# The low parts of the gate weights of the attention, made by VectorE at the end of each step instead of by GpSimd

## Chip, cores and metric

One NeuronCore of one Trainium2 chip runs the whole program. The metric is device time in microseconds (us) of one execution; three executions of the kernel before are given, and one execution was recorded by the hardware profiler.

## What is computed

Two transformer blocks of two layers each, on 256 tokens of width 1024, in float32. The change touches the second block alone. In it a layer is: feed-forward, mixer, feed-forward. Of the mixer the reference says:

```
qa, ka, va, qb_, kb, vb, qc, kc, vc, gate_logits = jnp.split(h @ w_in[l], split_points, axis=-1)
y_a = mixer_a(...)     # 8 heads, full attention, rotary
y_b = mixer_b(...)     # 8 heads, window with bias and a sink
y_c = mixer_c(...)     # 4 heads, two maps each: p[0] - lam * p[1], with bias
ys = jnp.stack([y_a, y_b, y_c], axis=2)
branches = jnp.einsum('bsnw,nwd->bsnd', ys, w_branch[l])
gates = jax.nn.sigmoid(gate_logits.reshape(b, s, N_BRANCH, D_MODEL))
merged = jnp.sum(gates * branches, axis=2)
x = x + merged @ w_out[l]
```

So a layer has 8 + 8 + 8 = 24 maps of attention scores (256 x 256 each), and gate logits of 3 x 1024 columns, which are 24 blocks of 128 columns ("gates" below, numbered 0 to 23).

## The kernel before

**Weights.** All weights come from memory as units of 128 x 1024 float32 through four slots: SyncE's queue loads a unit into `raw[s]`, ScalarE copies it, rounded, to `w_hi[s]` (`split_hi`, L450), and a third engine writes the remainder `raw - w_hi` to `w_lo[s]`. That is VectorE in most of the program (`split_lo`, L465, the instruction at L471) and GpSimd in the gates of the second block (`pool_split_lo`, L459, the instruction at L463). TensorE multiplies with both parts (three matmuls for each pair of blocks, `three`, L483). `lo_ready[s]` tells TensorE that a unit can be used and SyncE that `raw[s]` can be loaded again.

**Steps of the attention.** In the second block the 24 maps are worked through in steps i, written out in Python by three functions that keep the same i (`pe_attention`, L1694, `act_attention`, L1761, `dve_attention`, L1804); there is no scheduler, and each engine runs its list in order and waits on semaphores. Maps 0 to 7 are of kind a, 8 to 15 of kind b, 16 to 23 of kind c. In step i

- TensorE computes, if i is even, the scores of maps i and i + 1 (L1708), then the four transposes ("turn") of map i - 1 (L1725; for kind c of the odd maps alone), then, if i is odd, the values of maps i - 3 and i - 2 of kinds a and b (L1751), or of map i - 2 of kind c (L1740), then gate i + 3, 24 matmuls (L483);
- ScalarE copies the turned map i - 1 to SBUF (L1769, which also waits for the values of two maps before), reads a value (L1779 or L1776), makes the exponentials of map i (L1790, two instructions; for kind b a third at L1793), and then for gate i + 2 the tanh (L1691) and `w_hi` of the unit that takes that slot next (`act_gate`, L1688, and L457);
- VectorE scales the probabilities of map i - 1 (L1814 to L1819; for the odd maps of kind c also the difference of the two maps, L1825), then adds the bias to the scores of map i (kinds b and c, L1840) and takes their maximum (L1845 or L1847, for kind b also L1849), and in odd steps writes a low part of a value (L1856).

`gates_at(E, i - 1)` (L1673) gives gate i + 2 for i = 1 to 21. Gates 0 to 2 are computed before the steps, while VectorE works on the rotary embedding (`ROPE_GATES`, L169). In steps 21 to 25 units of the branches take the place of gates on TensorE.

**GpSimd** runs beside the steps with a list of its own: in each layer the low parts of all 24 gates' slots in the order of the gates, each as soon as ScalarE's `w_hi` is there, then those of four branch units and eight additions (`pool_branches`, L2224). It computes the gates' part in a loop at L2675:

```
for g in range(GATES):
    pool_split_lo(E, E.mid(5, g))
pool_branches(E)
```

The unit split for gate g is the one that TensorE uses in gate g + 4, four steps later.

Of the kernel before, what the change touches and what calls it, by code (L numbers as in the profile page):

```python
# [166 lines left out]
GATES = N_BRANCH * KT  # L167
HEAD_BANKS = (((5, 6, 7, 0), (6, 7, 1, 4)), ((6, 7, 5, 4),))
ROPE_GATES = 3  # L169
# [70 lines left out]
def build(nc, x_t, mem_t, w_full, finals, consts, params, out_t):  # L240

    stack = ExitStack()
    with stack:
# [162 lines left out]
        def p2(E, name, a=0, n=1):  # L406
            at = AT_SECOND + E.l * N_SECOND + SECOND_COLS[name][0] + a
            return param[:, at:at + n]

        def heads(ap, n=4):  # L410
            return ap.rearrange("p (h t) -> p h t", h=n)

        def tile_cut(t):
            return slice(t * TOK, (t + 1) * TOK)
# [50 lines left out]
        def split_lo(E, u, it=0):  # L465

            if not E.more(u):
                return
            s = u % SLOTS
            dve.wait_ge(hi_ready[s], E.turn(u) + 2 + it)  # L470
            nc.vector.tensor_tensor(w_lo[s], raw[s][:, :], w_hi[s].bitcast(F32), ALU.subtract).then_inc(lo_ready[s], 1)  # L471
# [1196 lines left out]
        def attention_tiles(E):  # L1668
            return (probs1, probs_t1, stat1) if E.block == 0 else (probs2, probs_t2, stat2)
# [3 lines left out]
        def gates_at(E, step):  # L1673
            g = ROPE_GATES + step
            return [g] if E.block == 1 and ROPE_GATES <= g < GATES else []

        def branches_at(E, step):

            m = ROPE_GATES + step - GATES
            return [m] if E.block == 1 and m >= 0 else []  # L1680
# [123 lines left out]
        def dve_attention(E, maps):  # L1804
            probs, probs_t, stat = attention_tiles(E)
            for i in range(len(maps) + 4):
                if 1 <= i <= len(maps):
                    m = maps[i - 1]
                    n = i - 1
                    st = stat[:, n % 3, :]  # L1810
                    dve.wait_ge(sems["s_exp"], E.after("s_exp", 2 * n + 2))
                    if m["kind"] == "b":
                        dve.wait_ge(sems["s_sinkexp"], E.after("s_sinkexp", m["biased"] + 1))
                        nc.vector.tensor_tensor(st[:, 4:6], st[:, 4:6], st[:, 8:10], ALU.add).then_inc(sems["s_sinksum"], 1)  # L1814
                        dve.wait_ge(sems["s_sinksum"], E.after("s_sinksum", m["biased"] + 1))
                    nc.vector.reciprocal(st[:, 6:8], st[:, 4:6]).then_inc(sems["s_rec"], 1)
                    dve.wait_ge(sems["s_rec"], E.after("s_rec", n + 1))
                    for t in range(TT):
                        nc.vector.tensor_scalar(probs[:, n % 3, tile_cut(t)], probs[:, n % 3, tile_cut(t)],  # L1819
                                                st[:, 6 + t:7 + t], None, ALU.mult).then_inc(sems["s_p"], 1)  # L1820
                    if m["kind"] == "c" and n % 2:
                        if m["head"] == HEADS:
                            dve.wait_ge(sems["lam"], E.after("lam", 3))
                        dve.wait_ge(sems["s_p"], E.after("s_p", 2 * n + 2))
                        nc.vector.scalar_tensor_tensor(out=probs[:, n % 3, :], in0=probs[:, n % 3, :], scalar=lam[:, 3:4],  # L1825
                                                       in1=probs[:, (n - 1) % 3, :], op0=ALU.mult,
                                                       op1=ALU.add).then_inc(sems["s_diff"], 1)
                if i < len(maps):
                    m = maps[i]
                    st = stat[:, i % 3, :]  # L1830
                    scores = bank[4 + i % 2][:, :]
                    dve.wait_ge(sems["s_ps"], E.after("s_ps", i + 1))
                    if m["kind"] in "bc":
                        if i >= 3 and maps[i - 3]["use"] is not None:
                            dve.wait_ge(sems["pt_ps"], E.after("pt_ps", maps[i - 3]["use"] + 1))
                        elif i >= 3:
                            dve.wait_ge(sems["s_diff"], E.after("s_diff", maps[i - 3]["head"] - HEADS + 1))
                        for t in range(TT):
                            at = (1 - t) * P
                            nc.vector.tensor_tensor(probs[:, i % 3, tile_cut(t)], bias[:, m["head"], at:at + TOK],  # L1840
                                                    scores[:, tile_cut(t)], ALU.add).then_inc(sems["s_bias"], 1)
                        scores = probs[:, i % 3, :]
                        dve.wait_ge(sems["s_bias"], E.after("s_bias", 2 * m["biased"] + 2))
                    if m["kind"] != "b":
                        nc.vector.tensor_reduce(st[:, 2:4], heads(scores, TT), AX_X, ALU.max, negate=True).then_inc(sems["s_neg"], 1)  # L1845
                    else:
                        nc.vector.tensor_reduce(st[:, 0:2], heads(scores, TT), AX_X, ALU.max).then_inc(sems["s_max"], 1)  # L1847
                        dve.wait_ge(sems["s_max"], E.after("s_max", m["biased"] + 1))
                        nc.vector.tensor_scalar(st[:, 2:4], st[:, 0:2], p2(E, "sink", m["head"]), -1.0, ALU.max,  # L1849
                                                ALU.mult).then_inc(sems["s_neg"], 1)  # L1850
                if i >= 4 and maps[i - 4]["use"] is not None:
                    m = maps[i - 4]
                    u = m["use"]
                    if m["kind"] in "ab" and u % 2:
                        dve.wait_ge(sems["y_hi"], E.after("y_hi", u // 2 + 1))
                        nc.vector.tensor_tensor(y_lo[:, u // 2, :], bank[(u // 2) % 2][:, 0:TOK],  # L1856
                                                y_hi[:, u // 2, :].bitcast(F32), ALU.subtract).then_inc(sems["y_lo"], 1)
                for m in branches_at(E, i - 1):
                    if m <= SLOTS:
                        dve_gated(E, m)  # L1860
# [781 lines left out]
        @block.gpsimd  # L2642
        def _(pool):
            E = Place()
            for part in ("x_loaded", "x_rest_loaded"):
                pool.wait_ge(sems[part], 16)
                pool.sem_inc(sems["h_ready"], 2)
            pool.wait_ge(sems["mem_loaded"], 16)
            for b in range(KT):
                if b == 0:  # L2650
                    nc.gpsimd.tensor_tensor(mem_sum[:, :], mem[:, 0, :], mem[:, 0, :], ALU.mult).then_inc(sems["mem_sq"], 1)
                    continue
                sq = bias_mem[:, b % 2 * TOK:(b % 2 + 1) * TOK]
                nc.gpsimd.tensor_tensor(sq, mem[:, b, :], mem[:, b, :], ALU.mult).then_inc(sems["mem_sq"], 1)
                pool.wait_ge(sems["mem_sq"], 2 * b)
                nc.gpsimd.tensor_tensor(mem_sum[:, :], mem_sum[:, :], sq, ALU.add).then_inc(sems["mem_sq"], 1)
            for r in range(2):
                pool.wait_ge(sems["mem_sq"], 15 + r)
                other = slice((1 - r) * SB_DIM, (2 - r) * SB_DIM)
                nc.gpsimd.memset(sb_k[other, r:SB_HEADS:2, :], 0.0).then_inc(sems["mem_sq"], 1)  # L2660
            pool.wait_ge(sems["mem_sq"], 17)
            nc.gpsimd.memset(sb_v[:, :, :, SB_DIM:2 * SB_DIM].rearrange("p t q d -> p (t q) d"), 0.0).then_inc(sems["mem_sq"], 1)
            pool.wait_ge(sems["mem_sq"], 18)
            for E.l in range(DEPTH):
                pool_gdn(E)
                pool.wait_ge(sems["pads"], E.after("pads", 2))
                pool_stick(E)
            pool.wait_ge(sems["const_loaded"], 16)
            pool.wait_ge(sems["bias_loaded"], 16 * BIAS_PIECES)
            for hd in range(HEADS):  # L2670
                nc.gpsimd.tensor_tensor(bias[:, hd, :], bias[:, hd, :], c("window"), ALU.add).then_inc(sems["bias_window"], 1)
            E.block = 1
            for E.l in range(DEPTH):
                pool_pads(E)
                for g in range(GATES):  # L2675
                    pool_split_lo(E, E.mid(5, g))
                pool_branches(E)

# [158 lines left out]
```

## Time and profile before

| what | value |
|---|---|
| three executions | 2519.49, 2513.41, 2519.65 us; median 2519.49 us |
| the profiled execution | 2518.29 us, its span from first to last instruction 2516.5 us |
| busy: TensorE, VectorE, ScalarE, GpSimd | 2479.6, 1531.5, 1346.9, 255.5 us |
| attention of the first of the two layers, scores of map 0 to the end of the last branch unit of the steps | 1562.67 to 1677.89 us |
| mean granted clock of TensorE | 0.999 |

How to read it: the profiled execution took 1.8 us more than its span, and lies 1.2 us under the median of the three. TensorE is busy for nearly the whole span, so what the other engines do costs time only where TensorE waits for it. The profile's line numbers are those of the program before.

### The profile page before, as it was taken

The numbers are of one execution on the slowest core, as the hardware profiler recorded it, in microseconds if no ns is written. First come the engines' busy times: TensorE is split into PE (matmuls) and PEld (weight loads), VectorE is DVE, ScalarE is ACT, GpSimd is POOL, SyncE is SP. The second block draws the span as 40 slices with busy tenths as digits, with TensorE's granted clock in tenths as the row PEclk, the third lists the DMA queues.
The fourth block names the chain that finished last, engine by engine and source line by source line (L and its number), as shares of the span: only waits on it lengthen the run. The fifth ranks groups of instructions, "written<-read, shape, count | busy, mean of one in ns | idle before, by whom it ended". The sixth has DMA issues, their size and how long they took to land.

```text
span 2516.5 us, 47973 instructions
## 1 busy us (share of the span) xinstructions
PE 2479.6 (99%) x19246; PEld 2312.7 (92%) x19246; DVE 1531.5 (61%) x2036; ACT 1346.9 (54%) x2077; POOL 255.5 (10%) x164
## 2 busy tenths in 40 slices
PE   9999999999999999999999999999999999999998
PEld 8989998999999999899989989799989988888997
DVE  5658756565565774656656556566555655567654
ACT  5447555544544664655555445665445445565543
POOL 0200220000000002100100001460000000354000
PEclk9999999999999999999999999999999999999999
DMA  6655414465655552348656555345555655434654
GB/s 235 207 186 172 136 67 160 143 197 195 198 198 193 168 166 70 126 142 228 205 178 202 194 177 161 110 145 187 188 189 186 195 193 168 135 111 167 201 188 139
DMA packets 118382, 428.10 MB, mean 170 GB/s; under 512 B 13164, under 2 KB 14956, under 8 KB 117804
## 3 DMA queue, kind: packets, MB, share of 16 engines
q1 hardware_dynamic: 117696, 424.82, 51.8%
q8 instruction: 150, 2.46, 0.4%
q10 hardware_dynamic: 492, 0.46, 0.1%
q14 instruction: 44, 0.36, 0.0%
HBM read 423.79 MB, written 1.44 MB: 169 GB/s over the span
## 4 chain that ended last, share of the span: by engine, by line
PE 92%; DVE 4%; ACT 2%; issue 1%; DMA 0%; ACTq 0%; SPq 0%; DVEq 0%; POOLq 0%
PE bank L483 41%; PE bank L694 39%; PE bank L503 2%; PE bank L1004 2%; PE bank L1708 1%; PE bank L1104 1%; DVE lo_slots L471 1%; PE bank L633 1%; PE bank L1725 1%; PE bank L1751 1%; PE bank L1895 1%; PE bank L1871 1%; DVE rope_mem L2108 1%; ACT hi_slots L457 0%; ACT probs L1790 0%
## 5 line engine op out<-in xcount | busy, mean ns | idle before, releaser
L471 DVE TENSOR_TENSOR lo_slots<-raw,hi_slots 128x1024 fp32r<-128x1024 f32 x732 | 901.1, 1237 | 696.3 <-ACT hi_slots L457 695.9
L457 ACT ACTIVATE hi_slots<-raw 128x1024 fp32r<-128x1024 f32 x788 | 830.7, 1058 | 737.2 <-PE bank L694 453.0
L694 PE MATMUL bank<-x_hi_room,hi_slots 128*128 128x256 f32 x2816 | 786.0, 279 | 1.7 <-DVE x_lo_room L663 1.2
L694 PE MATMUL bank<-x_lo_room,hi_slots 128*128 128x256 f32 x2816 | 784.1, 278 | 0.0
L694 PE MATMUL bank<-x_hi_room,lo_slots 128*128 128x256 f32 x2816 | 784.0, 278 | 0.0
L694 PEld LDWEIGHTS bank<-x_lo_room,hi_slots 128*128 128x128 f32 x2816 | 534.4, 190 | 0.1
L694 PEld LDWEIGHTS bank<-x_hi_room,hi_slots 128*128 128x128 f32 x2816 | 529.7, 188 | 3.9 <-issue 3.6
L694 PEld LDWEIGHTS bank<-x_hi_room,lo_slots 128*128 128x128 f32 x2816 | 530.0, 188 | 0.0
L483 PE MATMUL bank<-x_hi_room,hi_slots 128*128 128x256 f32 x1152 | 327.7, 285 | 1.9 <-DVE x_lo_room L663 1.4
L483 PE MATMUL bank<-x_lo_room,hi_slots 128*128 128x256 f32 x1152 | 319.7, 278 | 0.0
L483 PE MATMUL bank<-x_hi_room,lo_slots 128*128 128x256 f32 x1152 | 319.6, 277 | 0.0
L483 PE MATMUL bank<-hi_slots,hid_hi 128*128 128x512 f32 x704 | 274.4, 390 | 0.0
L483 PE MATMUL bank<-hi_slots,hid_lo 128*128 128x512 f32 x704 | 273.9, 389 | 0.0
L483 PE MATMUL bank<-lo_slots,hid_hi 128*128 128x512 f32 x704 | 273.9, 389 | 0.0
L483 PEld LDWEIGHTS bank<-x_hi_room,hi_slots 128*128 128x128 f32 x1152 | 217.5, 189 | 12.4 <-issue 10.6
L483 PEld LDWEIGHTS bank<-x_lo_room,hi_slots 128*128 128x128 f32 x1152 | 216.9, 188 | 1.2 <-issue 1.0
L483 PEld LDWEIGHTS bank<-x_hi_room,lo_slots 128*128 128x128 f32 x1152 | 216.9, 188 | 0.0
L483 PEld LDWEIGHTS bank<-hi_slots,hid_lo 128*128 128x128 f32 x704 | 132.2, 188 | 27.4
L483 PEld LDWEIGHTS bank<-hi_slots,hid_hi 128*128 128x128 f32 x704 | 132.2, 188 | 27.2
L483 PEld LDWEIGHTS bank<-lo_slots,hid_hi 128*128 128x128 f32 x704 | 132.2, 188 | 27.0
L463 POOL TENSOR_TENSOR lo_slots<-raw,hi_slots 128x1024 fp32r<-128x1024 f32 x56 | 135.8, 2426 | 183.5 <-ACT hi_slots L457 183.5
L1481 POOL TENSOR_TENSOR level<-gdn_sq,const 128x256 f32<-128x256 f32 x24 | 24.3, 1024 | 785.6 <-DVE gdn_sq L1422 776.5
(336 smaller groups left out, 3125.0 us busy)
## 6 DMA issues: line engine op xcount, KB each, us to landing
raw<-w_full SPq DMA_DIRECT2D x792, 512.0 KB, 4.1
bias_mem<-bias_rows SPq DMA_DIRECT2D x8, 288.0 KB, 6.4
mem<-mem_t SPq DMA_DIRECT2D x2, 1024.0 KB, 8.4
const<-consts SPq DMA_DIRECT2D x1, 1664.0 KB, 8.8
h<-x_t SPq DMA_DIRECT2D x2, 512.0 KB, 7.8
final<-finals SPq DMA_DIRECT2D x2, 512.0 KB, 6.4
out_t<-h SPq DMA_DIRECT2D x4, 256.0 KB, 2.7
bias_rows<-junk ACTq DMA_DIRECT2D x1, 384.0 KB
```

What stands on the lines that cost most here:

```text
L457: nc.scalar.activation(w_hi[s], raw[s][:, :], ACT.Copy).then_inc(hi_ready[s], 1)
L463: nc.gpsimd.tensor_tensor(w_lo[s], raw[s][:, :], w_hi[s].bitcast(F32), ALU.subtract).then_inc(lo_ready[s], 1)
L471: nc.vector.tensor_tensor(w_lo[s], raw[s][:, :], w_hi[s].bitcast(F32), ALU.subtract).then_inc(lo_ready[s], 1)
L483: mm = nc.tensor.matmul(out, lhsT=a, rhs=b, start=start and n == 0, stop=stop and n == len(passes) - 1)
L503: nc.tensor.matmul(out, lhsT=x[:, r, cut], rhs=w[:, two, row], start=r + n == 0, stop=r == KT - 1 and n == 2)
L633: return nc.tensor.transpose(turned(banks, k)[:, t * P:(t + 1) * P], src[:, t, k * P:(k + 1) * P], c("ident"))
L694: mm = nc.tensor.matmul(out, lhsT=w[:, part], rhs=x[:, k, :], start=k == 0 and b % 2 == 0 and n == 0, stop=k == KT - 1 and b % 2 == 1 and ...
L1004: nc.tensor.matmul(out, lhsT=x[:, k, cut], rhs=w[:, s:s + 2, row], start=k + i == 0, stop=last and i == 2)
L1104: mm = nc.tensor.matmul(out[rows, chunk_rows(hd)], lhsT=left[rows, chunk_rows(hd)], rhs=right(rows, hd), start=True, stop=True)
L1708: mm = nc.tensor.matmul(bank[4 + r][:, tile_cut(t)], lhsT=m["q"][:, t * P:(t + 1) * P], rhs=m["k"], start=True, stop=True)
L1725: mm = nc.tensor.transpose(bank[6 + u % 2][:, at:at + P], src[:, t * TOK + kt * P:t * TOK + kt * P + P], c("ident"))
L1751: mm = nc.tensor.matmul(bank[pair % 2][rows, 0:TOK], lhsT=vab[:, 2 * kt + (m["kind"] == "b"), at:at + HEAD_DIM], rhs=probs_t[:, r, tile_cu ...
```

## The change

```
@@ dve_attention
                         nc.vector.tensor_tensor(y_lo[:, u // 2, :], bank[(u // 2) % 2][:, 0:TOK],
                                                 y_hi[:, u // 2, :].bitcast(F32), ALU.subtract).then_inc(sems["y_lo"], 1)
+                for g in gates_at(E, i - 1):
+                    split_lo(E, E.mid(5, g))
                 for m in branches_at(E, i - 1):
                     if m <= SLOTS:
                         dve_gated(E, m)
@@ gpsimd
                 pool_pads(E)
-                for g in range(GATES):
+                for g in range(ROPE_GATES):
                     pool_split_lo(E, E.mid(5, g))
                 pool_branches(E)
```

In each of the two layers 21 low parts (gates 3 to 23) leave GpSimd and become the last thing but one that VectorE does in steps 1 to 21. The lists of TensorE, ScalarE and SyncE are the same as before.

VectorE's list in an odd step of kind b, before (L1814 is the first instruction of the step, `mem` holds the maxima and sums):

```order
L1814 TENSOR_TENSOR mem<-mem 128x2 [waits s_sinkexp,s_exp]
L1816 RECIPROCAL mem<-mem 128x2 [waits s_sinksum]
L1819 TENSOR_SCALAR probs<-probs,mem 128x256 [waits s_rec]
L1840 TENSOR_TENSOR probs<-bias_mem,bank 128x256 [waits pt_ps,s_ps]
L1847 TENSOR_REDUCE mem<-probs 128x2 [waits s_bias]
L1849 TENSOR_SCALAR mem<-mem,param 128x2 [waits s_max]
L1856 TENSOR_TENSOR y_lo<-bank,y_hi 128x256 [waits y_hi]
```

The next row of that list is L1814 of the next step. The end of an even step of the same kind and the beginning of the step behind it, in the changed kernel:

```order
L1847 TENSOR_REDUCE mem<-probs 128x2 [waits s_bias]
L1849 TENSOR_SCALAR mem<-mem,param 128x2 [waits s_max]
L471 TENSOR_TENSOR lo_slots<-raw,hi_slots 128x1024 [waits hi_ready2]
L1814 TENSOR_TENSOR mem<-mem 128x2 [waits s_sinkexp,s_exp]
L1816 RECIPROCAL mem<-mem 128x2 [waits s_sinksum]
L1819 TENSOR_SCALAR probs<-probs,mem 128x256 [waits s_rec]
```

Between the maximum of map i and the scaling of map i there now stands the low part of a weight unit (L471), and with it a wait for ScalarE's `w_hi` of the same step (`hi_ready`).

GpSimd's list in the first of the two layers, in the changed kernel, from the clearing of the values' pads (L2224) to the first addition of the merge (L2237):

```order
L2224 MEMSET mem 128x4x64 [waits bias_window,rope_sq]
L463 TENSOR_TENSOR lo_slots<-raw,hi_slots 128x1024 [waits hi_ready2]
L463 TENSOR_TENSOR lo_slots<-raw,hi_slots 128x1024 [waits hi_ready3]
L463 TENSOR_TENSOR lo_slots<-raw,hi_slots 128x1024 [waits hi_ready0]
L463 TENSOR_TENSOR lo_slots<-raw,hi_slots 128x1024 [waits hi_ready1]
L2237 TENSOR_TENSOR sig<-sig,merge_t 128x512 [waits bank_free2]
```

Of the rows L463 there are seven (three gates, four branch units; those that read alike are left out here) where there were 28.

## Rows read from the trace of the kernel before

**Rows 1.** Windows: the steps by kind, us, then busy of PE, PEld, DVE, ACT, POOL, clock.

```profile
1597.38:1637.48 40.10, 36.05 (x289) 30.45 (x288) 25.49 (x68) 25.47 (x68) 18.95 (x8) 1.00 0.32 108
1637.48:1662.05 24.57, 24.57 (x197) 22.17 (x196) 15.59 (x43) 16.62 (x43) 14.80 (x6) 1.00 0.35 117
```

**Rows 2.** Waits of TensorE: waited for, us in total, times, longest.

```profile
PE bank L1725 <- DVE probs L1819: 8.5, 10, 1.1
```

**Rows 3.** Timeline, kind a: start, us, engine, line, operation, idle before and releaser.

```profile
1582.82 0.17 DVE L1816 RECIPROCAL mem<-mem 128x2 f32<-128x2 f32 x1 [1.71 <-ACT probs L1790]
1583.69 0.66 PE L1725 MATMUL bank<-const,probs 128*128 128x128 f32 x4
1588.26 2.36 POOL L463 TENSOR_TENSOR lo_slots<-raw,hi_slots 128x1024 fp32r<-128x1024 f32 x1 [1.80 <-ACT hi_slots L457]
1588.32 1.13 PE L1708 MATMUL bank<-qa 64*128 64x256 f32 x8
1589.38 0.66 PE L1725 MATMUL bank<-const,probs 128*128 128x128 f32 x4
1593.15 2.37 POOL L463 TENSOR_TENSOR lo_slots<-raw,hi_slots 128x1024 fp32r<-128x1024 f32 x1 [2.52 <-ACT hi_slots L457]
1597.38 1.13 PE L1708 MATMUL bank<-qb 64*128 64x256 f32 x8
```

**Rows 4.** Timeline, kind b.

```profile
1611.72 0.16 DVE L1814 TENSOR_TENSOR mem<-mem 128x2 f32<-128x2 f32 x1 [1.42 <-ACT mem L1793]
1612.65 0.74 DVE L1840 TENSOR_TENSOR probs<-bias_mem,bank 128x256 f32<-128x256 f32 x2
1612.79 0.66 PE L1725 MATMUL bank<-const,probs 128*128 128x128 f32 x4 [1.02 <-DVE probs L1819]
1614.15 1.16 DVE L1849 TENSOR_SCALAR mem<-mem,param 128x2 f32<-128x2 f32 x1
1614.55 0.60 ACT L1769 ACTIVATE mem<-bank 128x512 f32<-128x512 f32 x1 [1.72 <-PE bank L1751]
1615.34 0.51 ACT L1790 ACTIVATE probs<-probs,mem 128x256 f32<-128x256 f32 x1 [0.19 <-DVE mem L1849]
1617.91 2.38 POOL L463 TENSOR_TENSOR lo_slots<-raw,hi_slots 128x1024 fp32r<-128x1024 f32 x1 [2.63 <-ACT hi_slots L457]
1618.49 0.75 DVE L1840 TENSOR_TENSOR probs<-bias_mem,bank 128x256 f32<-128x256 f32 x2 [0.75 <-PE bank L1708]
1622.93 2.37 POOL L463 TENSOR_TENSOR lo_slots<-raw,hi_slots 128x1024 fp32r<-128x1024 f32 x1 [2.63 <-ACT hi_slots L457]
```

**Rows 5.** Timeline, kind c.

```profile
1653.07 0.17 DVE L1816 RECIPROCAL mem<-mem 128x2 f32<-128x2 f32 x1 [0.83 <-ACT probs L1790]
1653.92 0.75 DVE L1825 SCALAR_TENSOR_TENSOR probs<-probs,mem 128x512 f32<-128x512 f32 x1
1655.14 0.75 DVE L1840 TENSOR_TENSOR probs<-bias_mem,bank 128x256 f32<-128x256 f32 x2 [0.47 <-PE bank L1708]
1657.78 0.17 DVE L1816 RECIPROCAL mem<-mem 128x2 f32<-128x2 f32 x1 [1.16 <-ACT probs L1790]
1659.04 2.40 POOL L463 TENSOR_TENSOR lo_slots<-raw,hi_slots 128x1024 fp32r<-128x1024 f32 x1 [2.12 <-ACT hi_slots L457]
1662.40 2.59 POOL L463 TENSOR_TENSOR lo_slots<-raw,hi_slots 128x1024 fp32r<-128x1024 f32 x1 [0.97 <-ACT hi_slots L457]
```

**Rows 6.** Timeline, VectorE: a low part and the instruction behind it, before the steps.

```profile
1554.64 1.23 DVE L471 TENSOR_TENSOR lo_slots<-raw,hi_slots 128x1024 fp32r<-128x1024 f32 x1
1555.79 0.41 DVE L2126 TENSOR_TENSOR rope_mem<-const,bank 128x256 f32<-128x256 f32 x1
```

**Rows 7.** Windows around the projections behind the feed-forward, columns as in rows 1.

```profile
1488.40:1492.20 3.80, 2.12 (x17) 1.71 (x16) 3.41 (x8) 2.12 (x8) 0.00 (x0) 1.00 0.00 0
2089.60:2093.00 3.40, 1.72 (x14) 1.44 (x14) 2.99 (x8) 1.72 (x7) 0.00 (x0) 0.99 0.02 8
2093.00:2096.40 3.40, 2.89 (x14) 2.52 (x13) 3.40 (x8) 3.40 (x9) 0.00 (x0) 0.51 0.38 112
```

More of the change, by code:

```diff
@@ L1857, in dve_attention @@
                                                 y_hi[:, u // 2, :].bitcast(F32), ALU.subtract).then_inc(sems["y_lo"], 1)
+                for g in gates_at(E, i - 1):
+                    split_lo(E, E.mid(5, g))
                 for m in branches_at(E, i - 1):
@@ L2674, in _ @@
                 pool_pads(E)
-                for g in range(GATES):
+                for g in range(ROPE_GATES):
                     pool_split_lo(E, E.mid(5, g))
```

## The prediction

> **What bounds the kernel now.** I read the busy shares first: TensorE is busy for nearly all of the span, so a change on other engines shows only where it makes TensorE wait, or wait less. Then the windows of the two stretches of steps that the change touches most [rows 1]: the eight steps of kind b take 40.10 us with 36.05 us of TensorE work, so a pair of steps (even and odd) takes 10.03 us, of which 1.0 us is waiting; six steps of kind c take 24.57 us, all of it busy, 8.19 us a pair. A pair of kind a is the distance of two scores of even maps, 1597.38 - 1588.32 = 9.06 us [rows 3], without a wait. The waits of TensorE name what is missing in kind b: ten times the scaled probabilities of VectorE, 8.5 us in all [rows 2].
>
> Last I read VectorE, ScalarE and GpSimd in time through one pair of each kind [rows 3 to 5]. The reader should see a chain through a step: VectorE scales map i - 1 and takes the maximum of map i; ScalarE makes the exponentials and then tanh and `w_hi`; GpSimd starts its low part at once when `w_hi` is there. VectorE meanwhile has gone on with step i + 1 as soon as the exponentials were there. GpSimd's start of L463 in these rows is therefore the moment at which the semaphore `hi_ready` is seen, and that is what VectorE will wait for now.
>
> **What the change moves.** GpSimd loses 42 low parts (21 in each of two layers), VectorE gets them. Work alone would not matter: VectorE was busy 25.49 of 40.10 us in kind b [rows 1], and 8 low parts add 8 x 1.15 = 9.2 us, which fits. 1.15 us is the distance from a low part to the next instruction of VectorE [rows 6]; GpSimd needed some 2.4. TensorE needs the unit four steps later, so that the low part itself has time, and the reload of `raw` likewise.
>
> What matters is the wait. At the end of step i VectorE now waits for the `w_hi` that ScalarE makes last in its step i. Behind that wait on VectorE's queue stands the scaling of map i, which TensorE needs for the turn in step i + 1, and behind that the maximum of map i + 1, which ScalarE needs for its exponentials. Before, exponentials, tanh and `w_hi` of step i ran beside VectorE's step i + 1; now VectorE, ScalarE and the low part follow each other in a ring, and a step lasts as long as once around it. I add up the ring from the rows, from VectorE's first instruction of a step to that of the next.
>
> *Kind a, odd step.* First instruction 1582.82, GpSimd's start 1588.26: 5.44 us [rows 3]. No slack lies in it: the turn begins 0.87 us after the start, ScalarE's copy waits for the values behind it, then come exponentials, tanh, `w_hi`. With the low part 5.44 + 1.15 = 6.59. *Even step.* The turn came late here, behind the scores, so I put it 0.87 us after the start as in the odd step; from turn to GpSimd's start 1593.15 - 1589.38 = 3.77 [rows 3]; with the low part 5.79. Pair 12.38 against 9.06, 1.66 us more in a step.
>
> *Kind b, odd step.* 1617.91 - 1611.72 = 6.19. In it ScalarE stood 0.19 us for L1849, which took 1.16 us beside GpSimd's instruction [rows 4]; that should go with it, so 6.00 + 1.15 = 7.15. *Even step.* From the start to the bias 1612.65 - 1611.72 = 0.93, from the bias to GpSimd's start 1622.93 - 1618.49 = 4.44 [rows 4], with the low part 6.52. Pair 13.67 against 10.03, 1.82 more in a step.
>
> *Kind c, even step.* 0.85 to the difference (1653.92 - 1653.07), 0.75 for it, from the bias on 1659.04 - 1655.14 = 3.90 [rows 5], with the low part 6.65. *Odd step.* 1662.40 - 1657.78 = 4.62 [rows 5], with the low part 5.77. Pair 12.42 against 8.19, 2.12 more in a step.
>
> Scores are not late in this ring: the next ones follow the gate of an odd step, about 5.4 us after its start (0.87 to the turn, then the 4.63 us from turn to scores of 1583.69 to 1588.32 [rows 3]), and the step now lasts 6.6 or more. So TensorE, which had no wait in kinds a and c, stands some 3.3 us in a pair of kind a, 4.7 in b, 4.2 in c.
>
> **The sum.** The low parts stand in steps 1 to 21: seven steps of kind a, eight of b, six of c. The first one I leave out, since VectorE is ahead there and no values are due yet. 6 x 1.66 + 8 x 1.82 + 6 x 2.12 = 10.0 + 14.6 + 12.7 = 37.3 us in a layer, 74.6 in two. Nothing behind the steps gives this back: TensorE is the bound there again, and what is loaded ahead in four slots is small.
>
> One price the steps do not show: the clock of TensorE with such gaps. The nearest rows are the projections behind the feed-forward, where TensorE is about half idle for 3.4 to 3.8 us. In one layer the granted clock stayed at 1.00, in the other it fell to 0.51, that is to 1.2 GHz, and stayed there for 3.40 us [rows 7], a loss of 1.7 us of TensorE's work. Bounds: nothing, or 1.7 us in each of 20 pairs, 34 us. A gap of 4 us and more in one pair of kind c or in two parts in b is like those rows; I take half of the 14 pairs of b and c to be hit, as one of two rows was, and half of the loss to count, since the gate's matmuls behind the turn and the values are not in the ring: 14 x 0.5 x 0.5 x 1.7 = 6 us. In all 74.6 + 6 = 81 us on the profiled 2518.29: about **2599 us** (that execution is 1.2 us under the median shown). That nothing falls is as near to the rows, and is inside the range.
>
> The Trainium skill speaks of this in "TensorE: Matmul & The Clock Gate", section "HAM oscillation — how this bites in real kernels": where each pass of a loop makes TensorE wait long enough, the clock falls anew in every pass, and every pass starts cold. By it the sum would take the upper bound of 34 us instead of 6. The fall in the second of the two layers agrees with it; that it did not fall in the first, after as sparse a stretch, shows that not every gap does it.
>
> **Rivals.**
> *The clock falls in every pair.* For it: the gaps return with each pair, and a gap of 3 to 4 us with nothing at all is emptier than the stretches of rows 7. Against it: between the gaps TensorE has 4 to 8 us of dense work. 2518.3 + 74.6 + 34 = 2627 us.
> *The clock stays at half through the steps.* Then TensorE's work of a pair doubles (9.06, 36.05 / 4 = 9.01, 8.19) and sets the pace: 18.1, 18.0 and 16.4 a pair against 9.06, 10.03 and 8.19, about 8.4 more in each of 20 pairs, 168 us: 2686 us. Against it: in rows 7 the full clock came back 3.4 us later with TensorE busy, and at half clock it would be always busy here.
> *Faster: the low part falls into VectorE's idle time.* If `w_hi` were there when VectorE comes to the end of its step, it would cost 1.15 us of idle time, GpSimd would no longer hold up VectorE (1.16 us for L1849, which is one of the smallest instructions), and of the 8.5 us of waits for the scaling [rows 2] most could go: down to 2510 us. It decides whether VectorE's list ends before or after ScalarE's. Against it: in the step of 1611.72 VectorE's last instruction of the chain begins at 1614.15, and `hi_ready` is seen at 1617.91 [rows 4].
> *No change:* TensorE's queue runs far enough ahead to hide the ring. It does not: the turn of map i waits for the scaling in the very next step, and in kind b it already waited. 2518 us, give or take 7.
>
> **How the numbers follow.** The ring with some falls of the clock 0.78, a fall in every pair 0.13, half clock throughout 0.04, faster 0.02, no change 0.03. A difference of 0.3% (7.5 us) is about what a measurement of this kernel can tell from none. So faster 0.02, same 0.03, slower 0.95. For the low end I take all steps of a and b at their even length (5.79 against 4.53, 6.52 against 5.01) and no fall of the clock: 6 x 1.26 + 8 x 1.51 + 12.7 = 32.3 in a layer, 2583 us, and 3 us less for a ring that closes a little faster than the rows: 2580. For the high end the fall in every pair, 2627. The half clock, faster and no change are left out, with a part of the case of every pair.
>
> **What would show it.** In the changed kernel's waits TensorE should wait for L1819 (or L1825) nearly once in every step from step 2 on, some 80 us in all instead of 8.5; VectorE should wait at L471 for ScalarE's L457 in the steps, two to four us each time; a pair of kind b should take about 13.7 us and one of kind c 12.4; GpSimd should have 14 instructions L463. L1849 should take 0.2 to 0.3 us in every step. The forecast is wrong if VectorE finds `w_hi` ready, if the extra per pair is alike in all kinds (then it is the work and not the ring), or if the granted clock is 0.5 through the steps.

## The result and the profile after

| | before | changed |
|---|---|---|
| executions, us | 2519.49, 2513.41, 2519.65 | 2599.93, 2604.46, 2604.44 |
| median | 2519.49 | 2604.44 |
| ratio, with its 95% interval | | 1.0346 (1.0322 to 1.0369) |
| the profiled execution, and its span | 2518.29, 2516.5 | 2599.93, 2598.1 |
| mean granted clock of TensorE | 0.999 | 0.988 |

The change made the kernel 3.5% slower: 85 us between the medians, 81.6 us between the profiled executions. From the profile after: the busy times, then the two groups of the low parts (count, busy us, mean ns, idle time before them and its releaser), VectorE's from the page, GpSimd's from the view of all lines.

```profile
PE 2504.6 (96%) x19246; PEld 2332.2 (90%) x19246; DVE 1569.3 (60%) x2078; ACT 1344.9 (52%) x2077; POOL 155.0 (6%) x122
...
L471 DVE TENSOR_TENSOR lo_slots<-raw,hi_slots 128x1024 fp32r<-128x1024 f32 x774 | 952.0, 1235 | 825.9 <-ACT hi_slots L457 825.6
```

```profile
L463 POOL TENSOR_TENSOR lo_slots<-raw,hi_slots 128x1024 fp32r<-128x1024 f32 x14 | 34.5, 2472 | 369.0 <-ACT hi_slots L457 369.0
```

The 42 low parts moved: VectorE has 42 instructions L471 more than before (774 against 732), GpSimd 14 L463 left. VectorE is busy 37.8 us more and still only 60% of the span, so it did not become the bound by its work. TensorE has the same 19246 matmuls and is busy 25.0 us longer with them. The rest of the 81.6 us is idle time, and the waits of TensorE name it: first of the kernel after, then the one row of before that [rows 2] lacks (us in total, times, longest).

```profile
PE bank L1725 <- DVE probs L1819: 46.1, 26, 3.2
...
PE bank L1725 <- DVE probs L1825: 20.4, 6, 4.1
```

```profile
PE bank L1725 <- DVE probs L1825: 1.4, 2, 0.7
```

46.1 + 20.4 against 8.5 [rows 2] + 1.4 is 56.6 us more, and 56.6 + 25.0 = 81.6: the span's whole difference. So two things are to be explained: waits for VectorE's scaled maps, and matmuls that take longer.

The timeline of after through steps of kind b shows both (start, us, engine, line, idle before and releaser; compare [rows 4]).

```profile
1617.28 1.23 DVE L471 TENSOR_TENSOR lo_slots<-raw,hi_slots 128x1024 fp32r<-128x1024 f32 x1 [2.56 <-ACT hi_slots L457]
1618.42 0.15 DVE L1814 TENSOR_TENSOR mem<-mem 128x2 f32<-128x2 f32 x1
...
1619.48 1.11 PE L1725 MATMUL bank<-const,probs 128*128 128x128 f32 x4 [2.96 <-DVE probs L1819]
...
1620.53 1.98 PE L1751 MATMUL bank<-mem 128*64 128x256 f32 x8
...
1622.60 0.60 ACT L1769 ACTIVATE mem<-bank 128x512 f32<-128x512 f32 x1 [5.35 <-PE bank L1751]
...
1625.61 1.22 DVE L471 TENSOR_TENSOR lo_slots<-raw,hi_slots 128x1024 fp32r<-128x1024 f32 x1 [4.21 <-ACT hi_slots L457]
...
1626.75 0.15 DVE L1814 TENSOR_TENSOR mem<-mem 128x2 f32<-128x2 f32 x1
...
1630.88 1.05 ACT L457 ACTIVATE hi_slots<-raw 128x1024 fp32r<-128x1024 f32 x1
...
1631.96 1.23 DVE L471 TENSOR_TENSOR lo_slots<-raw,hi_slots 128x1024 fp32r<-128x1024 f32 x1 [2.56 <-ACT hi_slots L457]
1633.10 0.15 DVE L1814 TENSOR_TENSOR mem<-mem 128x2 f32<-128x2 f32 x1
...
1634.16 0.66 PE L1725 MATMUL bank<-const,probs 128*128 128x128 f32 x4 [2.96 <-DVE probs L1819]
1634.75 1.08 PE L1751 MATMUL bank<-mem 128*64 128x256 f32 x8
...
1635.92 0.60 ACT L1769 ACTIVATE mem<-bank 128x512 f32<-128x512 f32 x1 [4.00 <-PE bank L1751]
1636.42 0.50 ACT L1790 ACTIVATE probs<-probs,mem 128x256 f32<-128x256 f32 x1
...
1638.94 1.23 DVE L471 TENSOR_TENSOR lo_slots<-raw,hi_slots 128x1024 fp32r<-128x1024 f32 x1 [2.86 <-ACT hi_slots L457]
1640.08 0.15 DVE L1814 TENSOR_TENSOR mem<-mem 128x2 f32<-128x2 f32 x1
```

In each step VectorE stands 2.6 to 4.2 us for ScalarE's `w_hi`, makes the low part 0.03 us after it, and begins the next step (L1814) at once behind it. Before, the wait at L1814 was 1.42 us, for ScalarE's sum [rows 4]. TensorE's turn follows 1.06 us after L1814 and, in the odd steps shown, had waited 2.96 us for it. The first odd step, 1618.42 to 1626.75, took 8.33 us, the even one behind it 6.35 and the next odd one, to 1640.08, 6.98. In that first step the turn took 1.11 us and the values 1.98, against 0.66 and 1.08 in the next odd step. Windows of after show why (us, then busy of PE, PEld, DVE, ACT, POOL, and the granted clock).

```profile
1616.20:1619.60 3.40, 0.44 (x4) 0.24 (x4) 2.25 (x6) 1.05 (x2) 0.00 (x0) 0.98 0.00 0
1619.60:1623.00 3.40, 3.40 (x15) 1.93 (x16) 1.73 (x5) 0.41 (x1) 0.00 (x0) 0.52 0.40 154
1629.80:1633.20 3.40, 1.40 (x13) 1.21 (x11) 1.24 (x2) 2.13 (x7) 0.00 (x0) 1.00 0.02 5
1633.20:1636.60 3.40, 2.44 (x19) 1.74 (x20) 2.74 (x9) 0.68 (x2) 0.00 (x0) 1.00 0.46 154
...
1575.00:1712.00 137.00, 104.06 (x724) 88.02 (x723) 72.39 (x164) 61.25 (x161) 1.21 (x1) 0.89 0.24 81
2230.00:2380.00 150.00, 121.61 (x878) 107.17 (x877) 88.45 (x181) 69.50 (x164) 21.24 (x10) 0.90 0.28 92
```

After a stretch in which TensorE worked 0.44 of 3.40 us the clock fell to 0.52, that is to 1.2 GHz; after one with 1.40 it stayed at 1.00. Over the last two stretches, one in each layer, it averages 0.89 and 0.90. Windows of 1.7 us put one after the other show seven such falls in each layer, five of about 3.4 us and two of about 6.8. Three of the fourteen lie in steps of kind a, and the last of each layer lies behind its last low part.

### The profile page after: what moved, and what is told of

It reads as the page before. It is cut to its first block, busy times and chain, and to the rows that moved or that the text cites. A ratio compares the mean times of both kernels' runs of the same rounds, so it can differ in the third digit from the quotient of the medians.

```text
span 2598.1 us, 47973 instructions
## 1 busy us (share of the span) xinstructions
PE 2504.6 (96%) x19246; PEld 2332.2 (90%) x19246; DVE 1569.3 (60%) x2078; ACT 1344.9 (52%) x2077; POOL 155.0 (6%) x122
## 4 chain that ended last, share of the span: by engine, by line
PE 87%; DVE 6%; ACT 5%; issue 2%; DMA 0%; ACTq 0%; SPq 0%; DVEq 0%; POOLq 0%
PE bank L694 38%; PE bank L483 37%; DVE lo_slots L471 2%; PE bank L503 2%; ACT hi_slots L457 2%; PE bank L1004 2%; ACT probs L1790 1%; PE bank L1104 1%; PE bank L1725 1%; PE bank L1751 1%; DVE probs L1819 1%; PE bank L633 1%; PE bank L1897 1%; PE bank L1873 1%; DVE rope_mem L2110 1%
## 5 line engine op out<-in xcount | busy, mean ns | idle before, releaser
L471 DVE TENSOR_TENSOR lo_slots<-raw,hi_slots 128x1024 fp32r<-128x1024 f32 x774 | 952.0, 1235 | 825.9 <-ACT hi_slots L457 825.6
L1769 ACT ACTIVATE mem<-bank 128x512 f32<-128x512 f32 x40 | 23.9, 598 | 138.6 <-PE bank L1725 75.8
L1725 PE MATMUL bank<-const,probs 128*128 128x128 f32 x160 | 29.0, 309 | 66.6 <-DVE probs L1819 46.1
```

Source lines behind the costliest of these rows:

```text
L1725: mm = nc.tensor.transpose(bank[6 + u % 2][:, at:at + P], src[:, t * TOK + kt * P:t * TOK + kt * P + P], c("ident"))
```

## The experiments

The theory is the ring: VectorE waits in step i for the `w_hi` of step i, and the next step's scaling stands behind that wait. The rivals are the work (1.15 us more of VectorE in each step, wherever it stands) and, for part of the sum, TensorE's clock. "Extra" below is against the kernel before as run beside each on the same chip (medians 2518.95 us for the first four kernels, 2512.65 us for the others).

### The same work, one gate later

VectorE makes in step i the low part whose `w_hi` ScalarE made in step i - 1.

```
-                for g in gates_at(E, i - 1):
+                for g in gates_at(E, i - 2):
                     split_lo(E, E.mid(5, g))
```

> The same 42 low parts on VectorE, at the same place in its list (end of a step), but in step i that of gate i + 1 instead of gate i + 2, so that ScalarE made its w_hi a step earlier. Ring theory (the wait for the w_hi of the same step is the whole cost): VectorE finds w_hi ready, the low part runs while VectorE would idle for the exponentials, and the time is that of the kernel before, 2510 to 2523 us. Work theory (42 instructions of 1.15 us on VectorE's path): 2518 + 48 = 2566 us.

Measured: 2517.67 us, ratio 0.9999 (0.9989 to 1.001). Waits of TensorE, and a low part in the timeline of this kernel:

```profile
PE bank L1725 <- DVE probs L1819: 8.0, 10, 0.9
```

```profile
1610.19 1.22 DVE L471 TENSOR_TENSOR lo_slots<-raw,hi_slots 128x1024 fp32r<-128x1024 f32 x1
1611.32 0.28 ACT L1793 ACTIVATE mem<-mem,param 128x2 f32<-128x2 f32 x1
1611.70 0.16 DVE L1814 TENSOR_TENSOR mem<-mem 128x2 f32<-128x2 f32 x1 [0.30 <-ACT mem L1793]
```

The low part begins without a wait and is done before ScalarE's sum that L1814 needs: of the 1.42 us that VectorE stood there before, 0.30 are left. All 42 low parts on VectorE cost nothing that can be measured; the theory of the work falls. What costs is which `w_hi` is waited for.

### The low part between scaling and maximum

The lagged low part, but ahead of the bias and maximum of map i instead of at the step's end (the edit is shown against the changed kernel): no wait on `w_hi` of the same step, but 1.15 us in the chain to the maximum, and there the `w_hi` of the step before is only just made.

```
                                                        op1=ALU.add).then_inc(sems["s_diff"], 1)
+                for g in gates_at(E, i - 2):
+                    split_lo(E, E.mid(5, g))
                 if i < len(maps):
...
-                for g in gates_at(E, i - 1):
-                    split_lo(E, E.mid(5, g))
```

> The low part of gate i + 2 on VectorE in the next step, behind the scaling of the probabilities (and the difference) and ahead of the bias and the maximum. The wait for w_hi stays, but the turn no longer stands behind it; the ring is then low part, bias, maximum, exponentials, tanh, w_hi: about 4.2 us in kind a (under the 4.5 us that TensorE needs, no cost), 5.5 in kind b against 5.0, 5.1 in kind c against 4.1. Ring theory: 2 x (8 x 0.47 + 6 x 1.0) = 19 us, about 2538 us, no fall of the clock. If the position in the step does not matter: 2600 us.

Measured: 2537.33 us, ratio 1.0068 (1.0049 to 1.0087). Timeline of this kernel, a low part that waits and then a step of kind b:

```profile
1599.82 1.23 DVE L471 TENSOR_TENSOR lo_slots<-raw,hi_slots 128x1024 fp32r<-128x1024 f32 x1 [0.41 <-ACT hi_slots L457]
...
1609.59 0.16 DVE L1814 TENSOR_TENSOR mem<-mem 128x2 f32<-128x2 f32 x1 [1.10 <-ACT mem L1793]
...
1610.74 1.23 DVE L471 TENSOR_TENSOR lo_slots<-raw,hi_slots 128x1024 fp32r<-128x1024 f32 x1
...
1615.03 0.16 DVE L1814 TENSOR_TENSOR mem<-mem 128x2 f32<-128x2 f32 x1 [1.42 <-ACT mem L1793]
```

A step of kind b takes 1615.03 - 1609.59 = 5.44 us against 5.01 [rows 1]; the steps of kind a take 30.22 us in all, as before (30.38). Here the idle time at L1814 stays and the maximum, which ScalarE waits for, comes later. In the steps of the two layers of the profiled execution kind b is 6.7 us longer than before and kind c 12.4 (there most steps take 4.99 and 5.3 us against 3.36 and 4.7); kind a takes what it took. So the low parts in the chain cost 17 us where no slack is left, and behind a wait for the same step's `w_hi` they cost five times that. Two things are not parted in the 17: VectorE still stood 4.0 us for `w_hi` at ten of the 21 low parts of the first layer, 0.4 at most, and the granted clock fell four times in the steps (0.995 over the profiled execution), where no fall was expected.

### The wait without the work

GpSimd makes the low parts as before, VectorE only waits where the change would have made it wait.

```
+                for g in gates_at(E, i - 1):
+                    u = E.mid(5, g)
+                    dve.wait_ge(hi_ready[u % SLOTS], E.turn(u) + 2)
```

> GpSimd keeps all low parts as in the kernel before; VectorE only waits at the end of steps 1 to 21 for the w_hi that the changed kernel waits for. Ring theory without contention: a step is 1.15 us shorter than in the changed kernel, about 2518 + 26 = 2545 us. With the hold-up of VectorE's scaling by GpSimd's low part, which now starts at the same moment and lasts 2.4 us: steps about 1 us longer than in the changed kernel, about 2640 us. If the wait costs nothing: 2518 us.

Measured: 2634.58 us, ratio 1.0463 (1.044 to 1.0487), more than the change itself. Waits of TensorE, then the timeline:

```profile
PE bank L1725 <- DVE probs L1819: 67.2, 32, 3.6
...
PE bank L1725 <- DVE probs L1825: 26.8, 6, 5.5
```

```profile
1612.97 2.62 DVE L1819 TENSOR_SCALAR probs<-probs,mem 128x256 f32<-128x256 f32 x2
...
1619.81 0.16 DVE L1814 TENSOR_TENSOR mem<-mem 128x2 f32<-128x2 f32 x1 [2.56 <-ACT hi_slots L457]
1619.85 2.34 POOL L463 TENSOR_TENSOR lo_slots<-raw,hi_slots 128x1024 fp32r<-128x1024 f32 x1 [4.67 <-ACT hi_slots L457]
...
1620.20 2.40 DVE L1819 TENSOR_SCALAR probs<-probs,mem 128x256 f32<-128x256 f32 x2
```

The wait alone makes the ring. It would have been cheaper than the change by the low part's 1.15 us in a step, had the wait not let VectorE and GpSimd start at the same moment: beside GpSimd's instruction the two scalings take 2.40 us in the 16 steps of kind b and about 2.6 in the other 26, instead of 0.62, and TensorE waits for them. 16 x (1.78 - 1.15) + 26 x (1.98 - 1.15) = 32 us more than the change, close to the 29 between the ratios (1.0463 - 1.0346, times 2518.95) and the 31 between the profiled executions. The clock fell more often here as well (mean 0.985 against 0.988), which this sum leaves out.

### The gaps filled

The change, with matmuls that nobody reads (14 ahead of the turn in odd steps of kinds a and b, 18 ahead of those of kind c, 304 in all), written over by the turn behind them. They take part of TensorE's idle time away and leave the ring. So that they can write to the turn's bank, TensorE's wait for that bank (`pt_sb`) moves ahead of them.

```
+                    if u >= 2:
+                        pe.wait_ge(sems["pt_sb"], E.after("pt_sb", u - 1))
+                    for n in range((14 if i % 2 and m["kind"] in "ab" else 18 if m["kind"] == "c" else 0) if 3 <= i <= 22 else 0):
+                        nc.tensor.matmul(bank[6 + u % 2][:, 0:TOK], lhsT=xm_hi[:, n % KT, 0:P], rhs=xm_hi[:, n % KT, :],
+                                         start=True, stop=True)
                     if m["kind"] == "c":
                         pe.wait_ge(sems["s_diff"], E.after("s_diff", m["head"] - HEADS + 1))
...
-                    if u >= 2:
-                        pe.wait_ge(sems["pt_sb"], E.after("pt_sb", u - 1))
```

> The changed kernel, with 14 (kinds a and b, odd steps) or 18 (kind c) matmuls of 256 columns ahead of TensorE's wait for the scaled probabilities, in steps 3 to 22, some 1.6 to 2.0 us that fill most of a gap of 2.3 to 4.1 us; their result is overwritten. If the falls of the clock cost time beside the ring: granted clock 1.00 in the steps and some 10 us less than the changed kernel (6 to 20), about 2590 us. If the falls lie in slack: the same 2600 us.

Measured: 2587.22 us, ratio 1.0273 (1.0256 to 1.029). Windows over the same stretches as above, and the beginnings of three steps of kind b (L1817 here is L1814 of the other kernels):

```profile
1575.00:1712.00 137.00, 115.23 (x922) 101.60 (x919) 76.77 (x175) 64.18 (x168) 4.22 (x2) 1.00 0.26 85
2230.00:2380.00 150.00, 132.43 (x1037) 119.23 (x1036) 93.68 (x181) 72.93 (x167) 26.84 (x12) 0.99 0.31 101
```

```profile
1618.22 0.15 DVE L1817 TENSOR_TENSOR mem<-mem 128x2 f32<-128x2 f32 x1
...
1625.19 0.15 DVE L1817 TENSOR_TENSOR mem<-mem 128x2 f32<-128x2 f32 x1
...
1631.55 0.15 DVE L1817 TENSOR_TENSOR mem<-mem 128x2 f32<-128x2 f32 x1
```

More work made the changed kernel faster. The clock stays at 1.00 and 0.99, and the odd step takes 6.97 us, the even one 6.36. What is left, 68 us between the medians, is the ring nearly without the clock (one fall of it is left in the steps).

### One kind at a time

Three kernels, each with the change in the steps of one kind alone (1 to 7, 8 to 15, 16 to 21); for kind b:

```
+                for g in gates_at(E, i - 1):
+                    if 8 <= i <= 15:
+                        split_lo(E, E.mid(5, g))
...
-                    pool_split_lo(E, E.mid(5, g))
+                    if g < ROPE_GATES or not 8 <= g - 2 <= 15:
+                        pool_split_lo(E, E.mid(5, g))
```

Kind a: 

> Only the low parts of steps 1 to 7 (kind a, 14 of 42) on VectorE at the end of their step, the others on GpSimd. Ring theory: 2 x 6 x 1.66 = 20 us, and up to 5 for falls of the clock: about 2541 us. If the cost were alike for each low part (work): a third of 85, about 2547 us, or 14 x 1.15 = 16 us.

Kind b: 

> Only the low parts of steps 8 to 15 (kind b, 16 of 42). Ring theory: 2 x 8 x 1.82 = 29 us, and up to 5 for falls of the clock: about 2550 us. If the cost were alike for each low part: 32 us.

Kind c: 

> Only the low parts of steps 16 to 21 (kind c, 12 of 42). Ring theory: 2 x 6 x 2.12 = 25 us, and up to 5 for falls of the clock: about 2547 us, and the three runs of one kind together make up the extra of the changed kernel, some 81 to 85 us. If the cost were alike for each low part: 24 us, which this run cannot tell from the ring; the one of kind a can.

| kind | median, us | ratio | extra by the ratio, us | per low part |
|---|---|---|---|---|
| a | 2539.34 | 1.0105 (1.0081 to 1.013) | 26 | 26 / 14 = 1.9 |
| b | 2545.48 | 1.0133 (1.0108 to 1.0159) | 33 | 33 / 16 = 2.1 |
| c | 2541.83 | 1.0125 (1.0101 to 1.0149) | 31 | 31 / 12 = 2.6 |

Each extra is uncertain by some 6 us. Kind b lies in the span expected of it as an extra, a and c lie about 1 us above theirs. The order of the kinds per low part is that of the forecast (1.66, 1.82, 2.12) only while the first low part of each layer is counted, which the forecast had left out: over the other twelve, kind a comes to 26 / 12 = 2.2 and stands above b. The sum of the three, 90 us, agrees with the changed kernel's 87 (0.0346 x 2512.65) within these intervals. With 90 / 42 = 2.1 us for each low part alike the three would be 30, 34 and 26 us, which the intervals do not exclude. So these runs show that every kind pays, and do not tell the ring from the work; the lagged kernel does. A by-product is the source view of L1849 (min, median and longest ns), first of the kernel with kind a, where GpSimd still splits in kind b, then of the one with kind b:

```profile
L1849 DVE TENSOR_SCALAR mem<-mem,param x16: 228/745/1162, 1613.7 to 2260.8; 128x2 f32<-128x2 f32 x16
```

```profile
L1849 DVE TENSOR_SCALAR mem<-mem,param x16: 228/228/231, 1599.8 to 2267.6; 128x2 f32<-128x2 f32 x16
```

### A version meant to beat both

The lagged low parts, and from map 10 on the scores of the next two maps ahead of the gate of the odd step instead of behind it, so that they no longer come late for the even step (`scores` holds the matmuls of L1708 as they were).

```
+EARLY = 10
...
+                if i < len(maps) and i % 2 == 0 and i < EARLY:
+                    scores(i)
...
+                if i % 2 and EARLY <= i + 1 < len(maps):
+                    scores(i + 1)
...
-                for g in gates_at(E, i - 1):
+                for g in gates_at(E, i - 2):
```

> The low part of gate i + 1 in step i on VectorE, and on TensorE the scores of maps 10 to 23 moved from the beginning of an even step to ahead of the gate of the odd step before. If TensorE's wait of 1 us in a pair of kind b comes from the chain scores, bias, maximum, exponentials, scaling, which then begins a gate earlier: six of the eight such waits go, 6 to 8 us less than the kernel before, about 2511 us. If VectorE and ScalarE are the bound there: 2518 us.

Measured: 2510.10 us, ratio 0.9991 (0.9976 to 1.0007): no difference that can be told from none, and a miss: the kernel before took 2512.65 us on this chip, so the gain is 2.5 us where 6 to 8 were expected. Timeline of a step of kind b (L1821, L1826 and L1730 here are L1814, L1819 and L1725):

```profile
1610.02 0.16 DVE L1821 TENSOR_TENSOR mem<-mem 128x2 f32<-128x2 f32 x1 [0.88 <-ACT mem L1800]
...
1611.09 0.66 PE L1730 MATMUL bank<-const,probs 128*128 128x128 f32 x4 [0.49 <-DVE probs L1826]
...
1614.71 0.16 DVE L1821 TENSOR_TENSOR mem<-mem 128x2 f32<-128x2 f32 x1 [0.58 <-ACT mem L1800]
```

The step takes 4.69 us instead of 5.01, but TensorE's work of a step is 36.05 / 8 = 4.51 [rows 1], and the rest of its wait stays: VectorE now stands for ScalarE's sum in both steps shown, which fits the other reading put on record, that those two engines set the pace there. The steps of the first layer shorten by 95.46 - 92.62 = 2.8 us, those of both by 5.4. The interval of the ratio reaches from 6.0 us less to 1.8 more, so the medians agree with that gain and with none.

## Why the prediction was right, and where it was off

**The ring, right, with errors that cancel.** Predicted from rows of before: 37.3 us in a layer, 74.6 in all. The kernel with filled gaps shows the ring nearly alone; its steps 1 to 21 (from one first reciprocal to the next) take 36.7 and 37.4 us more in the two layers than before. By kind:

| step | predicted, us | measured, gaps filled |
|---|---|---|
| a, odd and even | 6.59 and 5.79 | 6.53 and 5.80 |
| b, odd and even | 7.15 and 6.52 | 6.97 and 6.36 |
| c, even and odd | 6.65 and 5.77 | 6.59 to 6.65 and 5.71 |

These are the steps inside a kind; step 16, the first of kind c, took 5.86, and one step of kind c took 6.97 in the one fall of the clock that is left. The sum fits better than its parts. By kind the two layers gave 12.3 and 12.4 us for a, 12.4 and 12.5 for b, 12.0 and 12.5 for c, against 10.0, 14.6 and 12.7. The first low part, which the prediction put at nothing because VectorE is ahead there, costs as much extra as any other odd step of kind a: step 1 takes 5.97 us instead of 3.60, with a wait of 2.91 for `w_hi`. Rows of before, then of the kernel with filled gaps (L1819 there is L1816):

```profile
1565.68 0.17 DVE L1816 RECIPROCAL mem<-mem 128x2 f32<-128x2 f32 x1 [1.09 <-ACT probs L1790]
1569.28 0.17 DVE L1816 RECIPROCAL mem<-mem 128x2 f32<-128x2 f32 x1 [1.69 <-ACT probs L1790]
```

```profile
1569.43 0.17 DVE L1819 RECIPROCAL mem<-mem 128x2 f32<-128x2 f32 x1 [1.09 <-ACT probs L1793]
...
1574.26 1.22 DVE L471 TENSOR_TENSOR lo_slots<-raw,hi_slots 128x1024 fp32r<-128x1024 f32 x1 [2.91 <-ACT hi_slots L457]
1575.40 0.16 DVE L1819 RECIPROCAL mem<-mem 128x2 f32<-128x2 f32 x1
```

That these 2.4 us and the 2.1 by which kind b was put too high cancel in each layer is luck.

That the extra of the steps comes from the wait on the same step's `w_hi` is shown by the lagged kernel (nothing extra with the same work) and by the wait alone (more than the change without the work).

**Kind b, 0.17 us too long in a step.** This makes 1.2 us of the 2.1 in a layer; the rest is step 8, the first of the kind, which took 5.84 us before already and not 5.0. The step was put together from rows in which GpSimd still slowed L1849. For the odd step I took 0.19 us off for that. ScalarE's exponentials began 1615.34 - 1611.72 = 3.62 us after the step's start before [rows 4] and 1636.42 - 1633.10 = 3.32 now: 0.30 was due. In the even step, where L1849 took 0.33 us instead of 0.23, I took nothing off. Another 0.03 is that VectorE sees `w_hi` sooner than GpSimd, whose start I used as the moment of sight. That L1849 is held up by GpSimd's low part, which I had read from one row, is shown by the pair of source views above, and in the changed kernel all sixteen instances take 228 to 230 ns.

**The clock, too small.** The term was 6 us: 7 falls of 1.7 us, half of each counting. The trace has 14 falls, four of them twice as long: about 61 us at half clock, 31 us of TensorE's work. The filled gaps price them: 2599.93 against 2591.23 is 8.7 us between the profiled executions, 9.6 in the steps alone, and 18 us, give or take 7, between the ratios (1.0346 and 1.0273). So some 0.3 to 0.6 of the loss counts, where I had put a half, but of a loss two and a half times as large. The falls were mis-sized because I took kind a as free of them and one row of a fall as the length of all. That only a part counts has the reason that the prediction named, as far as the rows show it: the gate's matmuls are not in the ring, but the turn and the values are, and a fall over those lengthened the step from 6.98 us (1633.10 to 1640.08) to 8.33.

The Trainium skill, "TensorE: Matmul & The Clock Gate", section "HAM oscillation — how this bites in real kernels", describes a loop that falls to the low clock anew in each pass. Here a fall came in 12 of the 20 pairs, against the 7 of my term, so the page was nearer in the count though not every pass started cold. By the filled gaps the falls cost 9 to 18 us, not the 34 of the upper bound.

**The sum** came out at 81.6 us between the profiled executions, against 81 predicted, and that it is so close is partly luck. The ring took 74.1 us in the steps against 74.6, the clock 9.6 against 6, and 2.1 us come back behind the steps (they are 83.7 us longer in the two layers, the span 81.6), where the prediction gave nothing back. Between the medians the difference is 85 us and by the ratio 87. By the ratios the ring is 69 us (64 to 73), less than predicted, and the clock 18.

**The signs.** GpSimd has 14 instructions L463, as said. VectorE waits 2.6 to 4.2 us at L471 in the rows above, and 64.6 us in 21 waits in the first layer's steps, 4.9 at most; I had said two to four each. A pair of kind b takes 6.35 + 6.98 = 13.3 us without a fall and 14.7 with one, against 13.7; a pair of kind c 6.6 + 5.7 = 12.3 without a fall, against 12.4. TensorE's waits came to 66.5 us and not 80; the missing part shows as 25.0 us more of busy time, since a matmul at 1.2 GHz that fills a gap is counted as work. The forecast was to be wrong if the extra per pair were alike in all kinds. In the filled gaps it is 3.3 us in a, 3.3 in b and about 4.1 in c: a and b are alike, c is not, and this sign alone would not have decided between ring and work, which the lagged kernel did. The rivals: faster and no change fell with the waits, half clock throughout with the 0.89. The clock in every pair came closest.

## What to carry to other kernels

Before work is given to another engine with an in-order queue, ask what it waits for, when that is made, and what stands behind it: VectorE was idle for 40% of the span, and still a 1.2 us instruction in front of its queue cost 2 us a step, since its idle time lay behind that semaphore and not ahead of it. The same instruction one step later was free, as the unit was not needed for four steps. And an idle gap in a busy TensorE can cost more than itself, here 9 to 18 us by way of the clock, which is tested by filling it with matmuls that nobody reads. A step at the edge of a stretch, like the first one here, needs a price of its own.

## What the hardware showed beyond that

GpSimd's 128x1024 subtraction stretched two kinds of VectorE's instructions that started while it ran: the two scalings of 128x256 (L1819) from 0.62 to 2.40 us, ended 0.41 us after GpSimd's (1622.60 and 1622.19), and L1849 on 128x2 elements from 0.23 to 1.16 us. Not every instruction is hit: in the kernel before, the maximum L1847 ran from 1613.43 beside GpSimd's instruction of 1612.91 and took 0.69 us, as it does in the changed kernel without GpSimd. The source view of L1819 with the wait alone has the longest single one, 2379 ns, against a median of 352:

```profile
L1819 DVE TENSOR_SCALAR probs<-probs,mem x96: 340/352/2379, 1564.7 to 2384.4; 128x256 f32<-128x256 f32 x96
```

The Trainium skill, "SBUF — State Buffer", section "Who interferes with whom", says that a scaling like L1819's (a tensor_scalar) and an instruction of GpSimd can need the same pair of ports, and that the one issued second is blocked until the first is through. The trace agrees: VectorE's scaling was second by 0.35 us and ended only after GpSimd's instruction had. In the kernel before, the scalings and GpSimd's instructions happened to lie apart, and of these two kinds only L1849 met one.

Not settled: whether the clock costs nearer 9 or 18 us, since the two answers differ by no more than single executions of one kernel do.
